# Two more buffers for third expert matrices in layer two, and the first projection in token halves

## What was changed

Layer two's list of places for w2 grows from six to eight. The seventh is `H[:, 2048:4096]`, free since the normed and transposed rows of layer two (latent tokens alone) are now packed into `H[:, 0:2048]`; the eighth is made of a gate row that layer two doesn't use and of `NEGMU`, which becomes 128 partitions high. With them, the w2 of experts 3 and 11 are loaded ahead, at the pieces of experts 0 and 8. The projection `pu` is computed for the context tokens first (`puh`) and then for the latent ones, two of its three banks being banks 6 and 7. The steps around the end of layer one are reordered. The two `ret` rounds of layer two accumulate in the same PSUM banks. The gate row of `y` in layer one becomes a step of its own (`gsel`).

```diff
@@ w2_after: behind which first matrices the third ones are loaded
     if e == 0:
-        return [0, half, 1, half + 1, 2, half + 2]
-    return [e - half, e] if e >= half + 3 else []
+        return [0, half, 1, half + 1, 2, half + 2, 3]
+    if e == half:
+        return [half + 3]
+    return [e - half, e] if e >= half + 4 else []
...
@@ make_schedule
-        s += [("hT", l, 1, st, kp) for st in (0, 1) for kp in range(4)]
+        if l == 0:
+            s += [("hT", l, 1, 0, kp) for kp in range(4)]
+        s += [("puh", l, 0), ("puh", l, 1)]
+        s += [("norm", l, 1, tiles_q(l - 1)[-1])] if l else []
+        s += [("hT", l, 1, 1, kp) for kp in range(4)] + [("puh", l, 2)]
         s += [("pu", l, c) for c in range(ML_C)]
...
+            s += [("gsel", l, e)] if RETURN[l] > 1 or e < sr else []
             s += [] if swap else first
             s += [("yT", l, e)]
...
+            s += [("comb", l, tq[0])] if RETURN[l] == 1 and e == sr else []
             s += [("y", l, e)]
...
-            s += first if swap else []
+            s += [("gsel", l, e + 1)] + first if swap else []
...
         for i, t in enumerate(tq):
-            s += [("comb", l, t)] if RETURN[l] == 1 else []
+            s += [("comb", l, t)] if RETURN[l] == 1 and i else []
             s += [("ret", l, nr - 1, t)]
+            if l < DEPTH - 1 and i == T - 1:
+                s += [("hT", l + 1, 1, 0, kp) for kp in range(4)]
             if l < DEPTH - 1 and i:
                 s += [("norm", l + 1, 1, tq[i - 1])]
-        if l < DEPTH - 1:
-            s += [("norm", l + 1, 1, tq[-1])]
...
@@ build: places
+        HL = view(H, 0, KD, L)
...
-        NEGMU = sb("NEGMU", 2 * TOK, ML_H)
+        NEGMU = sb("NEGMU", 2 * TOK)
...
-            return XG[t - 2], (XG[2] if t == 2 else M[:, 4096:4096 + D])
+            return XG[t - 2], (XG[2] if t == 2 else N_R[:, 0:D])
...
-        W2B = [W2R[:, 0:2048], W2R[:, 2048:4096], PR[:, 0:2048], PR[:, 2048:4096], N_R[:, 2048:4096], X[:, 0:2048]]
-        w2_home, w2_user, used, user = {}, {}, [0] * 6, [None] * 6
+        W2B = [W2R[:, 0:2048], W2R[:, 2048:4096], PR[:, 0:2048], PR[:, 2048:4096], N_R[:, 2048:4096], X[:, 0:2048],
+               H[:, 2048:4096]]
+        W2H = [M[:, 4096:4096 + D], NEGMU[:, 0:D]]
+        w2_home, w2_user, used, user = {}, {}, [0] * 8, [None] * 8
...
-                b = n % 3 if l < DEPTH - 1 else (2, 3, 4, 5, 0, 1)[n % 6]
+                b = n % 3 if l < DEPTH - 1 else (2, 3, 4, 5, 0, 1, 7, 6)[n % 8]
...
@@ GpSimd, step gates of layer two
-                        pool.wait_ge(*full_of(("y", l - 1, len(rounds(l - 1)) - 1, 1)))
+                        pool.wait_ge(*full_of(("pu", l, 0)))
                     pool.memset(W2R[:, 0:1152], 0.0).then_inc(small_zero, 1)
...
@@ TensorE
+                elif k in ("puh", "pu"):
+                    key = ("pu",) + s[1:]
+                    st = 0 if k == "puh" else 1
...
+                    for kk in range(KD):
+                        ins = pe.matmul(bank_of(key)[:, L * st:L * st + L], w[:, kk, s[2] * P:(s[2] + 1) * P],
+                                        HT[:, kk, L * st:L * st + L], start=st == 0 and kk == 0,
+                                        stop=st == 1 and kk == KD - 1)
...
@@ TensorE, step ret
-                        pe.matmul(bank_of(s + (n,))[:, :], home_of(l, e, t), yo[:, 512 * n:512 * n + 512],
-                                  start=not by_products, stop=True).then_inc(full_of(s + (n,))[0], 1)
+                        ins = pe.matmul(bank_of(key)[:, :], home_of(l, e, t), yo[:, 512 * n:512 * n + 512],
+                                        start=e == stored_rounds(l) and not by_products, stop=e == last)
+                        if e == last:
+                            ins.then_inc(full_of(key)[0], 1)
...
@@ VectorE: additions of ret only behind the last round
-                elif k == "ret":
+                elif k == "ret" and s[2] == len(rounds(l)) - 1:
...
@@ VectorE: the gate row in a step of its own (it was in step y)
+                elif k == "gsel" and l < DEPTH - 1:
+                    e = s[2]
+                    yo = YO[expert_n(l, e) % 2]
...
+                    link(dve.scalar_tensor_tensor(yo, GB[:, 1, :], TABS[:, e, 3:4], GB[:, 0, :], ALU.mult, ALU.add))
```

More of the change, by code:

```diff
@@ L381, in build @@
             add(st)
+        elif k == "puh":
+            if st[2] >= 2:
+                add(("pu",) + st[1:])
         elif k == "pu":
-            add(st, ("w_u", l))
+            last_job_of_piece[("w_u", l)] = st
         elif k == "pz":
@@ L450, in build @@
                 last_job_of_piece[("w2", l, e)] = st + (1,)
-        elif k in ("rsend", "ret"):
+        elif k == "rsend":
             add(st + (0,))
             add(st + (1,))
+        elif k == "ret" and st[2] == stored_rounds(l):
+            add(("ret", l, len(rounds(l)) - 1, st[3], 0))
+            add(("ret", l, len(rounds(l)) - 1, st[3], 1))
     job_at = {k: i for i, k in enumerate(jobs)}
@@ L626, in build @@
         modk_used = sem("modk_used")
-        w2_loaded = [sem(f"w2_loaded_{i}") for i in range(6)]
+        w2_loaded = [sem(f"w2_loaded_{i}") for i in range(8)]
         pack_loaded = sem("pack_loaded")
@@ L695, in build @@
         sent_free = [sem(f"sent_free_{i}") for i in range(2)]
+        pu_full = [sem(f"pu_full_{i}") for i in range(2)]
+        pu_free = [sem(f"pu_free_{i}") for i in range(2)]
         xg_loaded = [sem(f"xg_loaded_{i}") for i in range(3)]
@@ L711, in sent, with aside, dense_banks @@
             return key[0] == "xT" and key[2] < DIRECT
+        def aside(key):
+            return key[0] == "pu" and key[2] < 2
         def bank_of(key):
-            return bank[RING + key[3]] if sent(key) else bank[job_at[key] % RING]
+            return bank[RING + key[3]] if sent(key) else bank[RING + key[2]] if aside(key) else bank[job_at[key] % RING]
+        def dense_banks(l):
+            return [bank[RING], bank[RING + 1]] + [bank_of(("y", l, len(rounds(l)) - 1, n)) for n in (0, 1)]
         def full_of(key):
@@ L719, in full_of @@
                 return sent_full[key[3]], key[1] + 1
+            if aside(key):
+                return pu_full[key[2]], key[1] + 1
             n = job_at[key]
@@ L726, in free_of @@
                 return sent_free[key[3]], key[1] + 1
+            if aside(key):
+                return pu_free[key[2]], key[1] + 1
             n = job_at[key]
@@ L784, in yo_free, with h2t @@
             return full_of(("ret", l, e, tiles_q(l)[-1], 1))
+        def h2t(l, kk, a_, b_):
+            return HT[:, kk, a_:b_] if l < DEPTH - 1 else HL[:, kk, a_ - L:b_ - L]
         def home_of(l, e, t):
@@ L927, in load_w2 @@
                 b, _ = w2_home[(l, e)]
+                if b == 7:
+                    for i in (0, 1):
+                        sp.dma_start(W2H[i], a["moe_w2"][l, e, i * P:(i + 1) * P, :]).then_inc(w2_loaded[b], 16)
+                    return
                 sp.dma_start(W2B[b].rearrange("p (k n) -> p k n", k=2),
@@ L936, in read_back @@
                 sp.wait_ge(*full_of(("xT", l, len(rounds(l)) - 1, 1)))
+                sp.wait_ge(*full_of(("ab", l, len(rounds(l)) - 2)))
                 for t in tiles_q(l):
@@ L1051, in w2_of @@
             b, n = w2_home[(l, e)]
-            return W2B[b].rearrange("p (k n) -> p k n", k=2), w2_loaded[b], 16 * n
+            if b == 7:
+                return W2H, w2_loaded[b], 32 * n
+            return [W2B[b][:, D * i:D * i + D] for i in (0, 1)], w2_loaded[b], 16 * n
         @block.gpsimd
@@ L1266, in _ @@
                         kk = 2 * kp + i
-                        ins = act.activation(HT[:, kk, st * L:(st + 1) * L], bank_of(s)[:, i * L:(i + 1) * L],
+                        cols = st * L, (st + 1) * L
+                        ins = act.activation(HT[:, kk, cols[0]:cols[1]] if w == 1 else h2t(l, kk, *cols),
+                                             bank_of(s)[:, i * L:(i + 1) * L],
                                              ACT.Identity, scale=AMv[l][:, w - 1, kk, st:st + 1],
@@ L1564, in _ @@
                     ins.then_inc(full_of(s)[0], 1)
-                elif k in ("pu", "pz"):
+                elif k in ("puh", "pu"):
+                    key = ("pu",) + s[1:]
+                    st = 0 if k == "puh" else 1
+                    if k == "puh" and s[2] >= 2:
+                        open_bank(key)
+                    if k == "puh" and l == 0:
+                        pe.wait_ge(cols_ready, 1)
+                    pe.wait_ge(*loaded(("w_u", l)))
+                    for kp in range(4):
+                        pe.wait_ge(*free_of(("hT", l, 1, st, kp)))
+                    w = slot(("w_u", l))[:, 0:KD * ML_W].rearrange("p (k n) -> p k n", k=KD)
+                    for kk in range(KD):
+                        ins = pe.matmul(bank_of(key)[:, L * st:L * st + L], w[:, kk, s[2] * P:(s[2] + 1) * P],
+                                        HT[:, kk, L * st:L * st + L], start=st == 0 and kk == 0,
```

(55 more changed lines are left out.)

18 lines of the change are left out of this document (9 added, 9 removed).

## What the kernel has to compute

```python
def layer(...):
    xn = rmsnorm(x, norm1_g) * (1 + sc1x) + sh1x
    yn = rmsnorm(y, norm1_g) * (1 + sc1y) + sh1y
    px = split_cols(xn @ w_in)
    py = split_cols(yn @ w_in)
    ...
    x = x + g1x * (jnp.concatenate([mla_x, ml_x, na_x], axis=-1) @ w_out)
    x = x + g2x * moe(rmsnorm(x, norm2_g) * (1 + sc2x) + sh2x, ...)

def moe(h, router_w, router_b, w1, w3, w2):
    ...                                   # gates: top 2 of 16 experts
    a = jnp.einsum('nd,edf->nef', t, w1)  # 1024 -> 256
    b = jnp.einsum('nd,edf->nef', t, w3)  # 1024 -> 256
    hid = jax.nn.silu(a) * b * gates[..., None].astype(t.dtype)
    return jnp.einsum('nef,efd->nd', hid, w2).reshape(B, L, D)
```

## Where the time went without the edit

| what | value |
|---|---|
| time, median of 3 runs | 1082.48 us (1078.68 to 1082.88) |
| the profiled execution, its own time | 1073.63 us |
| its span in the trace | 1071.5 us |
| TensorE (PE) busy | 952.2 us (89%) |
| VectorE (DVE) busy | 483.6 us (45%) |
| mean granted clock of TensorE | 0.954 of full speed |
| HBM read | 201.04 MB |

### One profiled run, no edit

One profiled execution on the slowest core, in us unless ns is written; L12 is line 12 of the kernel. 1 busy time (PEld: TensorE's weight loads), 2 busy tenths in 40 slices (PEclk: granted clock), 3 DMA queues, 4 the chain that ended last, 5 costly groups with the idle time before them and its releaser, 6 DMA issues.

```text
span 1071.5 us, 12357 instructions
## 1 busy us (share of the span) xinstructions
PE 952.2 (89%) x4347; PEld 529.1 (49%) x4347; DVE 483.6 (45%) x1171; ACT 256.5 (24%) x618; POOL 180.7 (17%) x221
## 2 busy tenths in 40 slices
PE   2599989998979998899999997999998699588887
PEld 0256454655566546544454444747564464533332
DVE  0304752676776235424334453266467651512125
ACT  0302203435545113110010112031345340311100
POOL 3416110111000001311211106102011100121000
PEclk9899989999989999999999998899899899799899
DMA  7978222466800105668887483522466007669993
GB/s 253 343 223 218 79 79 78 158 236 243 296 13 2 40 1 214 219 249 313 320 335 294 189 323 122 191 79 79 142 243 246 1 4 311 275 244 416 417 375 119
DMA packets 70738, 213.73 MB, mean 199 GB/s; under 512 B 10794, under 2 KB 19266, under 8 KB 61460
## 3 DMA queue, kind: packets, MB, share of 16 engines
q1 hardware_dynamic: 58880, 187.81, 46.9%
q0 software_dynamic: 10624, 21.87, 6.7%
q10 hardware_dynamic: 1172, 3.24, 0.8%
HBM read 201.04 MB, written 23.41 MB: 209 GB/s over the span
## 4 chain that ended last, share of the span: by engine, by line
PE 75%; DVE 11%; DMA 4%; issue 4%; ACT 2%; POOL 2%; ACTq 1%; SPq 0%; DVEq 0%; POOLq 0%
PE bank L1882 15%; PE bank L1588 8%; PE bank L1792 8%; PE bank L1498 7%; PE bank L1906 7%; PE bank L1576 7%; PE bank L1736 4%; PE bank L1545 3%; PE bank L1669 3%; PE bank L1757 2%; PE bank L1647 2%; POOL ST L1141 2%; DMA BRANCH<-in_w_mod 2%; DMA RINGW<-in_moe_w 1%; PE bank L1655 1%
## 5 line engine op out<-in xcount | busy, mean ns | idle before, releaser
L1882 PE MATMUL bank<-RINGW,NA 128*128 128x512 f32 (+1 forms) x448 | 174.2, 614 | 18.1 <-issue 12.8
L1141 POOL TENSOR_TENSOR ST<-ST,RT 128x1 f32<-128x1 f32 (+4 forms) x46 | 51.4, 1117 | 453.5 <-DVE ST L2042 228.8
L1882 PEld LDWEIGHTS bank<-RINGW,NA 128*128 128x128 f32 (+1 forms) x448 | 69.0, 171 | 116.1 <-issue 116.0
L1588 PE MATMUL bank<-RINGW,H 128*128 128x512 f32 (+4 forms) x384 | 122.4, 480 | 0.0
L1588 PEld LDWEIGHTS bank<-RINGW,H 128*128 128x128 f32 x384 | 71.2, 198 | 50.2 <-issue 45.6
L2580 DVE SCALAR_TENSOR_TENSOR BRANCH<-BRANCH,bank 128x256 f32<-128x256 f32 x24 | 10.1, 421 | 174.8 <-ACT BRANCH L1468 174.8
L1792 PE MATMUL bank<-RINGW,H 128*128 128x512 f32 x192 | 83.2, 593 | 0.0
L1576 PE MATMUL bank<-H,RINGW 128*128 128x512 f32 (+1 forms) x192 | 74.2, 545 | 2.9 <-ACT H L1267 2.9
L1468 ACT ACTIVATE BRANCH<-bank 128x256 f32<-128x256 f32 x24 | 9.2, 384 | 246.6 <-PE bank L1882 246.6
L1204 POOL DMA_INDIRECT pairs<-BRANCH,IDX x21 | 21.3, 1016 | 222.8 <-DVE BRANCH L2606 206.6
L1498 PE MATMUL bank<-IDENT,BRANCH 128*128 128x128 f32 (+1 forms) x311 | 44.9, 292 | 15.3 <-DVE BRANCH L2329 10.3
(11 more groups left out here) (316 smaller groups left out, 1461.9 us busy)
## 6 DMA issues: line engine op xcount, KB each, us to landing
RINGW<-in_moe_w SPq DMA_DIRECT2D x56, 1024.0 KB, 10.8
RINGW<-in_w_mod SPq DMA_DIRECT2D x23, 2048.0 KB, 8.3
W2R<-in_moe_w SPq DMA_DIRECT2D x15, 1024.0 KB, 5.1
PROJ<-in_moe_w SPq DMA_DIRECT2D x11, 1024.0 KB, 8.3
RINGW<-in_w_out SPq DMA_DIRECT2D x4, 2048.0 KB, 9.1
WORK<-in_moe_w SPq DMA_DIRECT2D x8, 1024.0 KB, 15.6
RINGW<-in_w_in SPq DMA_DIRECT2D x4, 1536.0 KB, 13.6
pairs<-NA POOLq DMA_DIRECT2D x12, 512.0 KB, 5.1
```

The source lines that it names most:

```text
L1141: pool.tensor_tensor(r[:, 0:w], m[:, 0:w], POOL_HALF[:, 0:w], ALU.pow).then_inc(rstd_ready, 1)
L1588: ins = pe.matmul(bank_of(s)[:, 0:nn], HT[:, kk, t * P:(t + 1) * P], wv[:, kk, off:off + nn], start=kk == 0, stop=kk == KD - 1)
L1882: ins = pe.matmul(bank_of(s)[seats, :], XGT[n % 2][:, kk, seats], w[:, kk, :], start=kk == 0, stop=kk == KD - 1)
```

## Expected

The prediction took layer two's expert rounds to be bound by the weight stream, with TensorE waits at the layers' boundary and the end. Gains of 5, 6, 1 and 2.5 us sum to 14.5 of 1082.5, so 1068 us, range 1060 to 1076.

## Timing with the edit

New time over old: 0.9851, so faster.

The changed kernel took 1062.0 us in the median of four runs (1059.2 to 1073.1), the kernel before 1082.7 us in its four (1078.7 to 1083.9). The ratio is 0.9851 with a 95% interval of 0.9801 to 0.9900, so 11 to 22 us less, most likely 16; the medians themselves are 20.7 us apart. Single runs scatter: 32 other runs of the kernel before, taken with the experiments, lie between 1069.7 and 1086.7 us. The profiled executions have spans of 1071.5 and 1057.0 us, 14.5 us apart.

The account below looks back on a forecast made before the run.

Parts of the forecast that it names:

- Rounds: Layer two's expert rounds: two new buffers take 2 MB out of the saturated weight stream, 5 us counted.
- The prediction's place for the loads: Ahead of layer two's rounds: the 2 MB move into pauses such as 935 to 940 us, stream share 0.03.
- Boundary: End of layer one: context half fills TensorE's idle time, scaling runs undisturbed, evacuations give part back; 6 us counted.
- context work in the wait: End of layer one: 24 half-width matmuls of the projection, about 5 us, fill TensorE's waits of 5.48 and 1.21 us.
- The memset's term: End of layer one: with the GpSimd memset later, VectorE's scaling takes some 0.75 us instead of 2.41 us.
- The counterweight: End of layer one: the new order puts some transposes' evacuation ahead of the last norms, giving back an unsized part.
- Layer one's projection: Layer one's own projection: 1 us counted as gain.
- Tail: End of the kernel: returns accumulate in PSUM, VectorE's additions go; 2.5 us counted of TensorE's 3.12 us wait.
- The way to a slower kernel: Layers' boundary and router: last norm behind evacuations, router transfers delayed; both costing 10 us, no stream gain: 1090 us; slower 0.03.
- router transfers delayed by the new loads: At the router: earlier loads delay its small transfers, so TensorE idles at a lower clock; part of the 1090 us case.

## Review

### Why the prediction was right, and where its terms were off

The prediction said 1068 us, 1060 to 1076; 1062.0 us was measured, nearer to the lower end. The medians are 20.7 us apart and the ratio gives 16 us. The prediction argued four gains: 5 us in layer two's expert rounds, 6 us at the boundary of the layers, 1 us in layer one's projection and 2.5 us at the end, in sum 14.5 us.

**The main cause of the measured gain** is time that TensorE lost around waits, removed at three places that don't touch each other, in nearly equal parts, and no single one. Between the two profiled executions these three stretches lost 11.6 us: TensorE's idle time in them fell from 31.4 to 22.9 us, and the other 3.1 us are the same work done in less time. Over the eight profiled executions: the rounds took 96.8 us in the mean of five kernels with the two new buffers and 101.3 us in the three without (4.4 us by the unrounded values); the boundary 55.6 us in the mean of four with the projection in halves and 60.3 us in the four without (4.7 us); the tail 28.3 us in five with the last two rounds' returns (the matmuls that send results back to their tokens) accumulated in PSUM and 32.2 us in the three without (3.9 us, or 3.0 us without the one of them whose last products ran at a clock of 0.63). Together that is 13.0 us (12.1), 1.2% of 1082.7. Each part's size is thus read from single executions; only for the whole, and for the returns, do timed runs show the loss when it is undone. With all three undone, and the rest of the change left in, the kernel took 0.9987 of the time before (0.9941 to 1.0034), against 0.9851 (0.9801 to 0.9900) with them.

**Rounds: right, 5 us counted, 4.4 us in the means.** The prediction took the wait of TensorE ahead of the first two matrices' products as a wait for weights, and 2 MB at 398 GB/s as 5.3 us of stream, of which 5 us would come back. With the two buffers alone taken away the rounds took 102.0 instead of 96.9 us. So that the stream sets the rounds is shown, but not all of the gain came as shorter waits. The waits for weights fell by 3.1 us, from 14.8 to 11.7 us, and as a 1.5 us wait for VectorE took the place of one of them, TensorE's idle time in the rounds fell by 1.6 us (16.3 to 14.7 us). The other 2.7 us are busy time for the same work. An example: the fifth round's products started without a wait and took 7.04 us, where they had followed a 4.20 us wait and taken 8.78 us; the sixth round, in turn, waited 5.57 us instead of 3.26, and its products took 9.6 us instead of 8.7. On TensorE's clock, the Trainium skill, page "TensorE: Matmul & The Clock Gate", Part 1, says that the gate is throttled by default and that activity releases it. The trace agrees: behind the 5.57 us wait the first rows on one weight buffer start 0.86 us apart (995.97 and 996.84 us), later ones 0.43 us (1001.61 and 1002.04 us). The prediction's place for the loads was off: it named the pause of the DMA engines ahead of the rounds (935 to 940 us before, 928 to 933 us after), but they were issued some 25 and 50 us ahead of it, and the pause stayed (share 0.05).

**Boundary: right in the mechanism, too large by 1.3 to 2.1 us, and with wrong parts.** The prediction expected 5 us of context work in the wait, plus up to 1.7 us from a GpSimd memset out of the way of VectorE, less something for evacuations, 6 us in all; 3.9 us was measured between the two profiled executions, 4.7 us in the means.
- The work was mis-sized. The prediction took a group of three rows, 1.53 us, for three full-width matmuls and got about 5 us for 24 half-width ones (by its own figures it would be 6.1 us). But that group was the cut start of a longer one, and a float32 matmul shows as two rows: 24 matmuls of the projection are 48 rows and take 20.84 us. So the context half is some 10 us, and its two banks ahead of the last transposes took 8.83 us. That is more than the wait it fills, so the gain is bounded by the idle time: 5.48 and 1.21 us of it were there before, and 2.87 us are left, ahead of the context half. Two smaller effects nearly cancel. The last transposes, now behind busy time and not behind a wait, took 1.91 us instead of 3.65 us. In 96 half-width rows the projection also took 22.8 us instead of 20.84 us; with the same rows at full clock (7.14 + 13.98 us in the kernel with six buffers) it is 21.1 us, so this loss is mostly clock.
- The memset's term was wrong. It counted up to 1.7 us for moving a GpSimd memset out of the way of VectorE's scaling of the last tile. The scaling did shrink from 2.41 to 0.75 us, but with the memset alone put back to its early place the boundary took 55.8 us against 56.1. Behind the context half nothing waits for that scaling, so the two gains do not add. On the slow scaling itself, the Trainium skill, page "GPSIMD Engine Reference", section "Key points", says that GpSimd shares its SBUF interfaces with VectorE, with contention for VectorE instructions in a 2-port perf mode or with two SBUF inputs. The 2.41 and 0.75 us agree with contention; no view of this case shows the mode.
- The counterweight, evacuations ahead of the last norm, was right: with the new order but the whole projection behind it, the wait ahead of the last transposes was 5.71 us, with the old order and the same memset 3.83 us, and the boundary took 60.3 us.

**Layer one's projection: wrong, 1 us counted, 0.1 us found.** The prediction expected the split to help there too. From the start of the transposes to the next projection it was 26.01 us before (44.30 to 70.31) and 25.90 us after (44.26 to 70.16). The wait there was only 1.68 us before, and 1.45 us of it is left.

**Tail: right in the mechanism, too small.** The prediction counted 2.5 us of the 3.12 us that TensorE waited for VectorE ahead of the last returns. The tail lost 3.4 us between the profiled executions, 3.9 us in the means (3.0 us without the slow one); with the returns alone put back in banks of their own it went from 27.9 to 31.2 us. The whole wait went, and the eight rows behind it took 3.69 instead of 5.32 us, 1.6 us that the prediction left out. The first 3.6 us behind the wait had the clock at 0.54 before, now it is 1.00. In the changed kernel the last round's products fell into a slower clock and gave 1.4 us of it back.

**The sum.** The terms' errors cancel in part: three were too large (by 0.6, 1.3 and 0.9 us) and one too small (by up to 1.4 us), so that the sum came out near is partly luck. 14.5 us were predicted, and it is 13.0 us by the means of the stretches and 16 us (11 to 22) by the timed runs. The 3 us between the last two can be scatter of the clock. Over 32 timed runs of the kernel before, which had mean granted clocks from 0.941 to 0.962, a line through them gives some 6 us more for 0.01 less clock (correlation -0.78). The four timed runs of the changed kernel had 0.9535 in the mean, those 32 had 0.9493. By that slope, my estimate of the gain at an equal clock is 12 us. It is not settled: the first 615 us of the program, where all changed kernels but for layer one's projection do the same work, took 616.1 to 626.5 us in the six experiments' profiles; the four timed runs of the changed kernel, from 1059.2 to 1073.1 us, don't settle a difference of 3 us. The way to a slower kernel that the prediction named, evacuations ahead of the last norm, is real (5.71 against 3.83 us of wait) but is paid for by the filled wait. Its other half, router transfers delayed by the new loads, was not seen. From the transposes ahead of the router to the first round's products it was 23.3 us before and 24.0 us after, and 23.1 to 23.3 us in the four variants that kept the two loads.

### What to carry to other kernels

Look for work that is ready, not only for a shorter wait: splitting a projection by tokens so that the half whose input is complete runs in the wait for the other half took off 4 to 5 us, while the new order with a whole projection, or the late memset alone, brought nothing. In a stretch set by the weight stream, what is moved ahead of it was worth somewhat less than its own transfer time here (4.4 us for 2 MB, which are 5.3 us at 398 GB/s). Before costing matmuls from a trace, divide a group's rows by the matmuls of the code, and don't add two gains that shorten the same wait.

### What the runs showed of the hardware that was not expected

- A wait that is shorter doesn't end earlier work by as much, since the clock moves too. Behind a wait of 5.48 us the projection took 20.84 us; behind one of 3.83 us it took 22.98 us in one kernel and 22.93 us in another. In all three the transposes ahead of it ran at the lower clock (3.65 us); in the first the projection then had the full clock from its start, in the second its first 11 us had 0.80. How far this hangs on the wait's length is open: behind the same wait of some 2.86 us the context half took 7.14 us in one kernel and 8.55 to 8.83 us in three others.
- The clock differs from one execution of a kernel to the next. The four timed runs of the changed kernel went from 1059.2 us at a mean granted clock of 0.959 to 1073.1 us at 0.947. Along the program, from 150 to 240 us, it was 0.99 in the profile of the kernel before, 0.97 in that of the changed one and 0.92 in that of the one with six places.
- The memsets' overlap made the scaling of a 128x1024 tile from SBUF to SBUF 3.2 times as long (2.41 against 0.75 us).
